# Which engine multiplies in the MLP's norm of the convolution layers: GpSimd or VectorE

## The chip, the cores and the metric

The kernel runs on the 8 cores of one Trainium2 chip. Each core computes one of the 8 samples, with all the weights, and no core waits for another. The metric is the device time of the slowest core in microseconds (us). A core has TensorE (PE; its weight load is PEld), VectorE (DVE), ScalarE (ACT), GpSimd (POOL) and SyncE (SP). Each engine works through its own queue in order, and waits on semaphores for the others.

## The reference

Four layers work on 2048 latent tokens and 256 context tokens of width 1024. Even layers (0, 2) mix by pooling and windowed attention, odd layers (1, 3) by a convolution module. Every layer ends with a squared-ReLU MLP of hidden width 4096. Every sub-layer starts with an RMSNorm and a modulation by a shift and a scale that come from the conditioning vector:

```
def rms_norm(z, g):
    zf = zf * lax.rsqrt(jnp.mean(zf * zf, axis=-1, keepdims=True) + NORM_EPS)
    return (zf * g).astype(z.dtype)
def modulate(z, shift, scale): return z * (1 + scale) + shift
# odd layers
a1, a2 = jnp.split(h @ w_pw1, 2, axis=-1); g = a1 * sigmoid(a2)
y = depthwise_conv(g, width 31) + b_dw
y = LayerNorm(y) * ln_g + ln_b;  out_x = (y * sigmoid(y)) @ w_pw2
x = x + g1 * out_x
x = x + g2 * (square(relu(modulate(rms_norm(x, norm2_g[l]), sh2, sc2) @ w1)) @ w2)
```

The context tokens are carried through layers 0 and 1 only, so layer 1 has five token tiles and layer 3 has four.

## The kernel before, in words

**Data.** The residual stream `X` (float32) and the bfloat16 operand `H` stay in SBUF with channels on the partitions: 8 chunks of 128 channels by 2304 tokens. Tokens are worked in tiles of 512 (four latent tiles, 0 to 3) and one of 256 (the context tile, 4, which comes first). Weights stream from HBM through POOL's DMA queue into ten half buffers (`wh`, `wr`), and are cast to bfloat16 on the way.

**A norm** (`norm`, line 247's recorder issues all of it; in the code its helper `piece` makes the operations) has four steps. ACT squares the tile into `H`. PE sums the squares over the channels by a matrix of ones. ACT takes Ln and Exp of the sums, which gives `RST`, the reciprocal root for each token. Then come eight pieces, one for each chunk of 128 channels, in two halves. The first half writes a float32 buffer `TMP` (two of them in turn), the second half, on ACT, writes the piece of `H`. The first half has two forms already. With `modeng="pool"`, POOL multiplies `X` by `RST`, and ACT then applies the scale (an operand in `AB`, one value for each channel) and the shift. With `modeng="dve"`, DVE does one operation, `X` times the scale times `RST`, and ACT adds only the shift. Before the change the second form is used by the first norms of layer 0 for three of five tiles, and nowhere else. A piece's first half may start when the piece two before it has gone through ACT, because there are two `TMP` buffers.

**A convolution layer** (`conv_mixer`) has three streams of PE units for each tile. A: the first pointwise product with the gate, whose result goes to HBM (`gscratch`). B: the result comes back as shifted copies (`g`), and the depthwise convolution is done by 32-wide matmuls with weights `w` that DVE makes for each chunk (from `ID` and `DWT`); ACT adds the bias (`yb`) and squares it (`ysq`), DVE casts it (`ybf`), and PE sums both over the channels by matrices of ones. After the eighth chunk `ln` computes mean and variance, and eight LayerNorm pieces follow: two DVE operations (`yb` minus the mean, `yb` times the factor) and one on ACT (the swish, written to `H`). C (lines 1049 to 1068): the second pointwise product, added to `X` by DVE. After the eighth C unit of a tile (line 1066) the MLP's norm of this tile is called. The MLP of a tile needs all of its `H`.

**The MLP** works a tile in eight slices of 512 hidden channels: four units of eight matmuls (ACT applies the ReLU into `RB`, DVE squares it into `hid`) and eight units of four matmuls (DVE adds the result times the gate into `X`, the group `X<-ps,MODV,X`).

**The order.** No engine chooses at run time. The program is emitted twice (`emit`): the first pass plans, the second writes the instructions in the planned order. The planner (`Flow.run`) keeps a clock for each engine from fixed costs: a DVE operation costs 0.16 us and 1/960 us for a column, a POOL multiply 0.18 us and 0.0021 us for a column, an ACT operation 0.17 us, 1/1200 us for a column and 0.09 us for each pointer operand. It takes the unit of the first stream whose inputs are ready within 0.25 us; the norm's sums come first, then the layer's C, B and A, and the MLP last. Norm pieces, LayerNorm pieces and squares are side tasks (`later`): each is put on its engine when that engine's clock and the task's inputs allow, the earliest first, and of equal ones the first entered. The costs do not depend on what another engine does at the time.

Of the kernel before, what the change touches and what calls it, by code (L numbers as in the profile page):

```python
# [45 lines left out]
class Sched:  # L46
# [172 lines left out]
    def mm(self, out, lhsT, rhs, start, stop, last, frac=1.0):  # L219
        n = 1  # L220
        for st_, ct in list(rhs.ap)[1:]:
            n *= int(ct)
        self.op("pe", "matmul", (out, lhsT, rhs), {"start": bool(start), "stop": bool(stop)}, [lhsT, rhs], [out],
                max(0.026, n / 2370.0 * frac), inc=last)
# [290 lines left out]
def build():  # L515
# [47 lines left out]
    with ExitStack() as st:  # L563
# [86 lines left out]
        def emit(plan):  # L650
# [60 lines left out]
            def wsl(w2d, c0, c1):  # L711
                return w2d[:, c0:c1].rearrange("(k p) n -> p k n", p=128)
# [196 lines left out]
            def resid(l, oc, n, t0, s, pb):  # L909
                STT(X[:, oc, t0:t0 + n], pb[:, 0:n], gate(l, 0, oc, s), X[:, oc, t0:t0 + n], ALU.mult, ALU.add)  # L910

            def conv_mixer(l, segs, qA, qB, qC):
# [136 lines left out]
                def C(si, j):  # L1049
                    t0, n, s, ti, lo, hi = segs[si]  # L1050
                    oc = j if si % 2 == 0 else (3 - j // 2) * 2 + j % 2

                    def f():
                        pb = bk.take()
                        sx = oc // 2
                        if ("o", sx) not in wh:
                            wh[("o", sx)] = W.get(wsl(pw2[i2], sx * 256, (sx + 1) * 256), 8, 256)
                        sl = wh[("o", sx)][0]
                        co = (oc % 2) * 128
                        for k in range(8):  # L1060
                            mm(pb[:, 0:n], sl[:, k, co:co + 128], H[:, k, t0:t0 + n], k == 0, k == 7, k == 7)
                        resid(l, oc, n, t0, s, pb)
                        if j % 2 == 1 and (j < 4 or si == nseg - 1):
                            W.release(wh.pop(("o", sx)))
                        if j == 7:
                            norm(l, 1, (t0, n, s, ti), QN, ())
                    return Unit(f, needs=(("ln", l, si, 7),), ins=[H[:, 7, t0:t0 + n]], nb=1, tok=("pw2", l, si) if j == 7 else None, ok=lambda: ("o", oc // 2) in wh or any(not b for b in W.busy),
                                wt=lambda: 0.0 if ("o", oc // 2) in wh else W.peek(8, 256))

# [323 lines left out]
            QN = fl.stream(0)  # L1393
# [163 lines left out]
```

How the kernel before makes its waits and increments, by code:

```python
        def run(e, q):  # L242
            for it in q:
                if it[0] == "wait":
                    e.wait_ge(it[1], it[2])
                else:
                    ins = getattr(e, it[1])(*it[2], **it[3])
                    if it[4] is not None:
                        ins.then_inc(it[4], it[5])
```

## Time and profile before

| | us |
|---|---|
| median of 3 runs | 3167.34 (3161.73 to 3167.56) |
| the profiled execution's own time | 3168.62 |
| its span on core 4, the slowest | 3167.0 |
| spans of the 8 cores | 3150.3 to 3167.0, granted clock 0.978 to 0.984 |

The span runs from the core's first to its last instruction. All times below are of core 4 in the profiled execution, in us from the start of the span unless marked ns. "PEclk" or "granted clock" is the share of TensorE's full 2.4 GHz that it was given. Every operation is recorded by one helper, so all rows have the line L247, and groups are told apart by the names of what they write and read: `TMP<-X,RST` is the norm's first half on POOL, `TMP<-X,AB,RST` the one on DVE, `H<-TMP,AB` the second half on ACT, `yb<-yb,mean` and `yb<-yb,var` the LayerNorm piece. Layer 1's convolution stage lies between about 850 and 1250 us, layer 3's between about 2400 and 2750.

### The profile page before, as it was taken

How to read it: one execution, taken by the hardware profiler on the slowest of the kernel's cores; microseconds unless marked ns; L12 is line 12 of the kernel's file. 1: busy time of each engine (PE TensorE's matmuls, PEld its weight loads, DVE VectorE, ACT ScalarE, POOL GpSimd, SP SyncE). 2: the span in 40 equal slices, each digit the busy share in tenths (PEclk: the TensorE clock that was granted, in tenths of full speed). 3: DMA queues.
4: the chain of work that ended last, by engine and by line, in shares of the span. 5: the costliest groups of instructions: out<-in, count | busy, mean ns of one | idle time of the engine just before them, and what ended most of it. 6: DMA issues, size and time to landing. Idle time of an engine off the chain costs nothing.

```text
span 3167.0 us, 50270 instructions; the slowest of 8 cores (3150.3 to 3167.0 us)
## 1 busy us (share of the span) xinstructions
PE 2982.2 (94%) x18160; PEld 1403.1 (44%) x18160; DVE 1822.0 (58%) x2695; ACT 1218.9 (38%) x1923; POOL 475.5 (15%) x438
## 2 busy tenths in 40 slices
PE   2899999999999887999999999999999988999997
PEld 1334545554554333555554334444444433444443
DVE  0554556566655666666666554656564565656666
ACT  3567511111565544111117776111127456321113
POOL 2201400000331213000004105000005022200000
PEclk8899999999999988999999999999999999999998
DMA  9913335442245743435422021453622483132202
GB/s 202 156 23 41 50 46 79 69 63 45 40 93 116 148 83 60 76 59 78 71 31 42 14 41 27 70 85 59 93 41 58 114 159 70 27 54 45 37 14 106
DMA packets 210767, 220.65 MB, mean 70 GB/s; under 512 B 12896, under 2 KB 183392, under 8 KB 210528
## 3 DMA queue, kind: packets, MB, share of 16 engines
q0 software_dynamic: 143136, 147.97, 32.3%
q1 hardware_dynamic: 67392, 69.47, 8.3%
q8 instruction: 153, 2.51, 0.3%
q14 instruction: 86, 0.70, 0.1%
HBM read 347.96 MB, written 17.40 MB: 115 GB/s over the span
## 4 chain that ended last, share of the span: by engine, by line
PE 88%; DMA 4%; DVE 3%; ACT 2%; issue 2%; SPq 0%; another core or an unknown queue 0%; POOL 0%; DVEq 0%; ACTq 0%; POOLq 0%
PE ps L247 88%; DMA wr<-w_mod 2%; DMA wr<-w_in 1%; DVE yb L247 1%; ACT P L247 1%; DMA g<-gscratch 1%; ACT H L247 1%; DVE outb L247 0%; DVE X L247 0%; ACT L247 0%; SPq L247 0%; DMA gscratch<-gst 0%; ACT yb L247 0%; DVE ybf L247 0%; ACT RST L247 0%
## 5 line engine op out<-in xcount | busy, mean ns | idle before, releaser
L247 PE MATMUL ps<-H,wr 128*128 128x512 bf16 (+1 forms) x6624 | 1401.8, 369 | 40.1 <-ACT H L247 22.2
L247 DVE SCALAR_TENSOR_TENSOR X<-ps,MODV,X 128x512 f32<-128x512 f32 (+1 forms) x1296 | 899.2, 718 | 203.9 <-PE ps L247 142.4
L247 PEld LDWEIGHTS ps<-H,wr 128*128 128x128 bf16 x6624 | 644.4, 98 | 750.7 <-issue 67.1
L247 PE MATMUL ps<-hid,wr 128*128 128x512 bf16 (+1 forms) x4608 | 966.3, 368 | 0.0
L247 ACT ACTIVATE RB<-ps 128x512 f32<-128x512 f32 (+1 forms) x648 | 370.0, 573 | 1401.0 <-PE ps L247 1373.7
L247 DVE TENSOR_TENSOR hid<-RB 128x512 bf16<-128x512 f32 (+1 forms) x576 | 391.5, 681 | 644.5 <-ACT RB L247 643.9
L247 PEld LDWEIGHTS ps<-hid,wr 128*128 128x128 bf16 x4608 | 451.1, 98 | 490.3 <-issue 2.2
L247 POOL TENSOR_TENSOR TMP<-X,RST 128x512 f32<-128x512 f32 (+1 forms) x272 | 338.7, 1269 | 473.2 <-ACT RST L247 327.2
L247 ACT ACTIVATE H<-TMP,AB 128x512 bf16<-128x512 f32 (+1 forms) x296 | 222.3, 773 | 96.0 <-POOL TMP L247 76.7
L247 POOL DMA_DIRECT2D wr<-w x64 | 52.8, 825 | 1117.5 <-PE ps L247 1116.8
L247 ACT ACTIVATE P<-ps 128x512 bf16<-128x512 f32 x320 | 166.0, 603 | 61.1 <-PE ps L247 61.0
L247 ACT ACTIVATE H<-X 128x1024 bf16<-128x1024 f32 (+1 forms) x164 | 156.8, 996 | 79.1 <-PE ps L247 47.7
L247 PE MATMUL ps<-g,w 128*32 128x512 bf16 (+1 forms) x2304 | 142.3, 393 | 8.1 <-DMA g<-gscratch 8.0
L247 PE MATMUL ps<-H,wh 128*128 128x512 bf16 (+1 forms) x656 | 139.6, 370 | 1.6 <-ACT H L247 1.0
L247 DVE SCALAR_TENSOR_TENSOR gst<-RB,ps 128x512 bf16<-128x512 f32 (+1 forms) x72 | 46.8, 657 | 135.8 <-PE ps L247 81.2
L247 DVE TENSOR_TENSOR P<-P,MSK 128x1024 bf16<-128x1024 bf16 x60 | 44.1, 735 | 116.2 <-ACT P L247 116.0
L247 POOL DMA_DIRECT2D wr<-w_mod x48 | 42.8, 892 | 442.0 <-PE ps L247 439.7
L247 ACT ACTIVATE yb<-ps,VEC 128x512 f32<-128x512 f32 (+1 forms) x72 | 47.4, 658 | 130.6 <-PE ps L247 130.6
L247 PEld LDWEIGHTS ps<-g,w 128*32 128x32 bf16 x2304 | 58.0, 101 | 87.4 <-issue 50.1
L247 PEld LDWEIGHTS ps<-H,wh 128*128 128x128 bf16 x656 | 64.2, 99 | 73.2 <-issue 6.9
L247 DVE TENSOR_TENSOR w<-ID,DWT 128x1024 bf16<-128x1024 bf16 x72 | 93.9, 1305 | 0.0
L247 PE MATMUL ps<-SC,wr 128*128 128x2 bf16 x1536 | 43.4, 163 | 51.6 <-DMA wr<-w_mod 51.2
(81 smaller groups left out, 1398.6 us busy)
## 6 DMA issues: line engine op xcount, KB each, us to landing
wr<-w POOLq DMA_DIRECT2D x64, 1024.0 KB, 10.5
wr<-w_mod POOLq DMA_DIRECT2D x48, 1024.0 KB, 11.3
g<-gscratch SPq DMA_DIRECT2D x256, 135.0 KB, 3.2
wh<-pw POOLq DMA_DIRECT2D x22, 512.0 KB, 8.8
X<-xT SPq DMA_DIRECT2D x4, 2048.0 KB, 27.0
wr<-pw POOLq DMA_DIRECT2D x8, 1024.0 KB, 9.5
gscratch<-gst SPq DMA_DIRECT2D x64, 128.0 KB, 1.8
outT<-outb SPq DMA_DIRECT2D x4, 2048.0 KB, 7.1
```

The lines of the kernel that those rows point to most:

```text
L247: ins = getattr(e, it[1])(*it[2], **it[3])
```

## The change

The call of the MLP's norm at the end of a tile's C units names the DVE form. Nothing else in the text of the kernel differs. The planner sees other costs, so the order of the instructions may differ from here on.

```diff
@@ -1063,7 +1063,7 @@
                         if j % 2 == 1 and (j < 4 or si == nseg - 1):
                             W.release(wh.pop(("o", sx)))
                         if j == 7:
-                            norm(l, 1, (t0, n, s, ti), QN, ())
+                            norm(l, 1, (t0, n, s, ti), QN, (), modeng="dve")
```

In nine norms (five tiles of layer 1, four of layer 3) each of the eight pieces is now: on DVE `TMP = (X * scale) * RST` in one scalar_tensor_tensor instead of `TMP = X * RST` on POOL, and on ACT `H = TMP + shift` instead of `H = TMP * scale + shift`. The piece's first half is entered as a side task of DVE instead of POOL. The norms of the even layers' MLPs, and the first norm of every layer, are as they were.

## Rows read from the trace of the kernel before

**Rows 1.** The page: busy us of each engine, share of the span, instructions.
```profile
PE 2982.2 (94%) x18160; PEld 1403.1 (44%) x18160; DVE 1822.0 (58%) x2695; ACT 1218.9 (38%) x1923; POOL 475.5 (15%) x438
```

**Rows 2.** Who PE waited for: us in total, times, longest us.
```profile
PE ps L247 <- DVE ybf L247: 31.4, 10, 7.7
PE ps L247 <- ACT H L247: 27.2, 16, 4.7
...
PE ps L247 <- DMA g<-gscratch: 8.0, 4, 2.9
```

**Rows 3.** Busy time by stretch: length, each engine's us, PEclk, DMA share, GB/s.
```profile
1050.00:1280.00 230.00, 195.06 (x1359) 88.90 (x1358) 148.84 (x190) 116.80 (x165) 54.62 (x44) 0.90 0.49 87
2560.00:2780.00 220.00, 197.54 (x1239) 83.74 (x1238) 139.66 (x183) 120.16 (x165) 51.97 (x41) 0.95 0.38 70
```

**Rows 4.** Four kinds of DVE operation: duration in ns, min/median/max; first and last start.
```profile
L247 DVE SCALAR_TENSOR_TENSOR X<-ps,MODV,X x1296: 472/750/754, 270.4 to 3143.0; 128x512 f32<-128x512 f32 x165, 128x256 f32<-128x256 f32 x21
L247 DVE TENSOR_TENSOR yb<-yb,mean x72: 413/684/4189, 921.1 to 2719.1; 128x512 f32<-128x512 f32 x64, 128x256 f32<-128x256 f32 x8
L247 DVE TENSOR_TENSOR yb<-yb,var x72: 424/693/5022, 922.8 to 2719.8; 128x512 f32<-128x512 f32 x64, 128x256 f32<-128x256 f32 x8
L247 DVE TENSOR_TENSOR w<-ID,DWT x72: 1210/1218/2295, 879.8 to 2656.1; 128x1024 bf16<-128x1024 bf16 x72
```

**Rows 5.** Timeline, 1075 to 1110: start, us, engine, operation, [idle before, releaser].
```profile
1077.62 3.81 DVE L247 TENSOR_TENSOR yb<-yb,var 128x512 f32<-128x512 f32 x1
1078.36 2.52 POOL L247 TENSOR_TENSOR TMP<-X,RST 128x512 f32<-128x512 f32 x2
...
1089.21 0.59 PE L247 MATMUL ps<-ybf,ONES 128*128 128x512 bf16 x1 [6.17 <-DVE ybf L247]
```

**Rows 6.** The timeline, 1180 to 1215.
```profile
1200.44 1.75 POOL L247 DMA_DIRECT2D wh<-pw  x2 [24.96 <-PE ps L247]
...
1202.33 5.02 DVE L247 TENSOR_TENSOR yb<-yb,var 128x512 f32<-128x512 f32 x1
1203.07 3.72 POOL L247 TENSOR_TENSOR TMP<-X,RST 128x512 f32<-128x512 f32 x3
...
1205.41 0.59 PE L247 MATMUL ps<-H,wr 128*128 128x512 bf16 x1 [4.73 <-ACT H L247]
```

**Rows 7.** The norm's first half, all of the span: busy us, mean ns, idle before.
```profile
L247 POOL TENSOR_TENSOR TMP<-X,RST 128x512 f32<-128x512 f32 x240 | 315.1, 1337 | 386.7 <-ACT RST L247 249.5 <-ACT H L247 136.9
...
L247 DVE SCALAR_TENSOR_TENSOR TMP<-X,AB,RST 128x512 f32<-128x512 f32 x16 | 11.6, 745 | 2.7 <-ACT H L247 2.7
...
L247 DVE SCALAR_TENSOR_TENSOR TMP<-X,AB,RST 128x256 f32<-128x256 f32 x8 | 3.5, 482 | 0.9 <-ACT H L247 0.9
```

**Rows 8.** By form in 1050 to 1250 (three rows), then in 2550 to 2750.
```profile
L247 DVE TENSOR_TENSOR yb<-yb,var 128x512 f32<-128x512 f32 x24 | 34.7, 1447 | 2.7 <-ACT var L247 0.3
L247 DVE TENSOR_TENSOR yb<-yb,mean 128x512 f32<-128x512 f32 x24 | 21.7, 904 | 0.0
L247 POOL TENSOR_TENSOR TMP<-X,RST 128x512 f32<-128x512 f32 x26 | 36.2, 1406 | 51.0 <-ACT RST L247 25.9 <-ACT H L247 25.1
...
L247 DVE TENSOR_TENSOR yb<-yb,mean 128x512 f32<-128x512 f32 x24 | 22.9, 955 | 0.0
L247 DVE TENSOR_TENSOR yb<-yb,var 128x512 f32<-128x512 f32 x24 | 19.3, 802 | 2.5
L247 DVE TENSOR_TENSOR w<-ID,DWT 128x1024 bf16<-128x1024 bf16 x14 | 19.2, 1370 | 0.0
```

**Rows 9.** ACT's half: DVE's form (100 to 130), POOL's (0 to 60).
```profile
L247 ACT ACTIVATE H<-TMP,AB 128x512 bf16<-128x512 f32 x8 | 5.4, 724 | 0.0
...
L247 ACT ACTIVATE H<-TMP,AB 128x512 bf16<-128x512 f32 x3 | 2.4, 812 | 2.3 <-POOL TMP L247 2.3
```

**Rows 10.** POOL's issues of the `wh<-pw` loads: duration in ns, min/median/max.
```profile
L247 POOL DMA_DIRECT2D wh<-pw x22: 873/883/950, 869.3 to 2730.4; - x22
```

**Rows 11.** The stretch after the wait at 1089, columns as in rows 3.
```profile
1090.00:1094.00 4.00, 4.00 (x34) 1.22 (x34) 3.90 (x5) 1.45 (x3) 1.99 (x1) 0.50 0.45 99
```

## The prediction

> **What bounds the kernel now.** I read the page's busy times first, then who TensorE (PE) waits for, then PE by stage, then DVE and GpSimd (POOL) operation by operation where PE stands still, and last the timeline in front of single waits. PE is the engine that sets the end: it is busy for 2982.2 of 3167.0 us, so 185 us of idle time and the time at the low clock are all that a change off PE can win. DVE is at 58%, POOL at 15% [rows 1]. PE's longest wait is for the first modulation weights at the start, which the change doesn't touch. The next two are 31.4 us for DVE's `ybf` (the cast in front of the LayerNorm sums) and 27.2 us for ACT's `H` (normalised tiles) [rows 2]. By stage they lie in two stretches, the second halves of the two convolution layers. In 1050 to 1280 us PE is busy 195.06 of 230 us, in 2560 to 2780 us 197.54 of 220 us: idle 34.9 + 22.5 = 57.4 us [rows 3]. These are exactly the stretches in which the MLP's norm of a convolution layer runs beside the LayerNorm pieces on DVE.
>
> What the reader should see there is that DVE does not run at its own speed. The LayerNorm multiply takes 693 ns at the median and 5022 ns at most, the subtraction 684 and 4189, the making of the depthwise weights 1218 and 2295. The residual operation, which has one tensor operand in SBUF and one in PSUM, never leaves 750 (754 at most) [rows 4]. At 1077.62 a DVE multiply is 3.81 us long and covers two POOL multiplies beside it; its end falls on theirs, and PE then waits 6.17 us for `ybf`, which stands behind it on DVE [rows 5]. At 1202.33 one is 5.02 us long beside three POOL multiplies, and PE waits 4.73 us for the first `H` piece and again before later ones [rows 6]. So a POOL multiply stops a DVE operation that reads two SBUF tensors.
>
> The order in which instructions are queued was computed beforehand from fixed costs that know nothing of this (0.69 us for a 512-wide DVE operation). PE work that could fill a wait, the MLP of the tiles already normalised, is queued behind it. PE's idle time in the two stretches is thus in large part time that the plan had not booked.
>
> **What is removed.** Eight POOL multiplies in each of nine norms: 5 tiles in layer 1 (one of 256 columns) and 4 in layer 3, 64 of 512 columns and 8 of 256. POOL's 1.34 us apiece [rows 7] is worth nothing itself, since POOL is idle 85% of the time. What counts is the stretch that they put on DVE. In 1050 to 1250 the 24 multiplies take 34.7 us where 24 x 0.693 = 16.6 would do (18.1 too many), the 24 subtractions 21.7 where 16.4 would do (5.3). In 2550 to 2750 it is 22.9 - 16.4 = 6.5, 19.3 - 16.6 = 2.7, and 19.2 - 14 x 1.218 = 2.1 for the weights [rows 4, 8]. Together 34.7 us of unbooked DVE time. It goes whole, because nothing else on POOL in these stages but its DMA issues is left.
>
> **What is added.** The kernel already has this operation in three of its first norms: 745 ns for 512 columns, 482 for 256 [rows 7]. 64 x 0.745 + 8 x 0.482 = 51.5 us of DVE. Of the nine norms, 50 pieces fall into the two measured stretches (26 in the first [rows 8], and 24 in the second by the same pattern): 50 x 0.745 = 37.3 us of DVE put in, 34.7 us taken out. DVE's load there stays what it was (+2.6 us). The difference is that the new load is booked: the plan charges an operation of this kind 0.69 us, so it queues MLP work ahead of a `ybf` that will be late, or gives DVE the pieces later. The cover for the added 37.3 us is that MLP work; if it were not queued there, the cost would be these 37.3 us against the 34.7, so +2.6 us.
>
> **What is moved.** The multiplies leave POOL's queue, and pass its DMA issues. Before 1203 us three issues stand in front of the norm (1200.44 to 1203.07 [rows 6]), about 2.5 us of delay in a place where PE waits for this norm; that delay goes. Issues that stood behind a multiply waiting for ACT come earlier; the list from which [rows 2] come has no wait of PE for the `w` and `pw` loads, so worth 0. SP's queue (the `g` loads and stores) has the same instructions; its order shifts with the plan, and PE waits 8 us for it in all [rows 2], so between -3 and +3 us. ACT still does eight pieces per norm, now with a constant in place of the second pointer operand: 724 ns where the present form takes 812 [rows 9]. That is 64 x 0.088 = 5.6 us off an engine at 38%; taken as 0, between 0 and -1.
>
> **An added wait.** The two TMP buffers now tie DVE to ACT: multiply c waits until ACT has read piece c-2, and behind it on DVE stand `ybf`, the `hid` squares and the residuals, for which PE waits. The trace shows it in the first norms: DVE stands 2.7 + 0.9 = 3.6 us for ACT `H` before 24 such multiplies [rows 7]. For 72 that is 11 us of DVE. Booked by the plan too, so I take 2 us of it on PE; the ends are 0 and 11.
>
> **A rule against it.** POOL's issues of the weight loads take 883 ns at the median and 950 at most with all of today's two-input DVE work beside them [rows 10], so by the rows more such DVE work costs them nothing. The Trainium skill (SBUF — State Buffer, SBUF: two separate sides) makes the two-input DVE operation and the GpSimd instruction exclusive against each other, whichever starts first, and warns that a DMA issued from the GpSimd queue can be starved by DVE. [...] The first half of the rule agrees with the long operations of [rows 5, 6].
>
> **TensorE's clock.** After the longer waits PE runs at a granted clock of 0.50, the 1.2 GHz level: 1090 to 1094 us is one such stretch, after the 6.17 us wait [rows 11]. Four us at half the rate are 2 us lost beyond each wait that closes. There are five such waits in the two stretches, so 10 us at most.
>
> **The sum.** Upper end of the gain: all of the idle time, 57.4, and 10 of clock: 67 us; no reason says that all of it goes, since waits for table loads and for the LayerNorm's own chain are in it. Lower end: the same order of work, +2.6 us. The unbooked stretch bounds what the mechanism explains: 34.7 us. I take 0.6 of it, because one operation's stretch is half of the first wait (3.81 - 0.69 = 3.1 of 6.2 us [rows 5]) and nearly all of the wait at 1205 (5.02 - 0.69 = 4.3 of 4.7 us [rows 6]), while some stretched operations stand before no wait: 21 us. Clock: two waits of the five gone, 4 us. POOL's issues no longer in front of a norm: 2 us. DVE's holds for ACT: -2 us. Together 25 us off the profiled execution's 3168.62 us (span 3167.0 and 1.6 around it), 3143.6. That execution is 1.3 us above the median of 3167.34, so 3142 us.
>
> **Rivals.**
> Rival 1, no difference: DVE gets as much as it loses (37.3 against 34.7 us), and the plan's fill is no better than before because its errors lie elsewhere (ACT's table loads, semaphore delays). For it: 23 us of the 57.4 are not explained by the stretch. Against: the largest single DVE operations (5.02, 4.19, 3.81) stand just before waits. It gives 3168 + 2.6 - 5 (2 of clock, 3 of POOL's issues) = 3163 to 3170.
>
> Rival 2, slower: DVE becomes the late engine in the joint LayerNorm and norm run. All eight LayerNorm pieces (8 x 1.38 = 11 us) are queued in front of the norm's eight (8 x 0.745 = 6 us), in one in-order queue. The next tile's `ybf` comes behind both, and the holds for ACT come on top. It decides where the last tile of a layer has no other MLP work to put in. Price: the full 11 us of holds and 14 us of the 51.5 that find no cover (the 14.2 us by which 51.5 exceeds the 37.3 in the stretches measured, where nothing is given back), less the 7 of clock and issues: +18, 3185 us. For it: PE's waits for `ybf` are already waits for this queue. Against: DVE is idle for more than 80 us of each of the two stretches [rows 3], mostly for PE.
>
> Rival 3, the large gain: the new plan closes nearly all the waits, 3168.6 - 57 = 3112 us less what stays at the DMA: about 3118.
>
> **How the numbers follow.** Forecast (a gain of 10 to 40 us) 0.56, rival 3 0.07, rival 1 0.17, rival 2 0.20. For this kernel 0.2% is 6.3 us, about what a measurement can tell from no change. Faster: 0.56 + 0.07 + a little of rival 1's lower side = 0.65; within 0.2%: 0.16; slower: 0.19. Range 3117 to 3178: down to rival 3, up to the greater part of rival 2. The likeliest case alone has 3128 to 3158.
>
> **What would show it.** In the changed kernel's profile POOL has 200 multiplies and DVE 96 of the TMP kind. The longest LayerNorm operation in the convolution layers should be near 0.7 us, none of 3 to 5 us; if they stay long, the cause was not POOL. PE's wait for `ybf` should fall from 31 us to under 15, PE idle in the two stretches from 57 to about 35, with fewer stretches at 0.50 clock. If the DVE times fall as said and PE's waits don't, the step from stretch to wait is wrong and rival 1 holds. If waits of PE for `ybf` or `hid` grow, with DVE waiting for ACT `H` by more than 10 us, it is rival 2.

## The result, and the profile after

The changed kernel takes 3154.09 us at the median, the kernel before 3165.32 beside it. The ratio is 0.9972, 95% interval 0.9960 to 0.9984: 9 us gained (5 to 13), where 25 were forecast. The medians are over all 18 executions of each kernel, and every ratio in this document is over those in which neither half of the chip ran slower at a lower clock. The sign was right and the time lies near the upper edge of the likeliest case's own range, but the gain is about a third of the 25. The profiled execution spans 3148.4 us.

The page of the changed kernel, busy times as in [rows 1]:

```profile
PE 2954.2 (94%) x17846; PEld 1403.1 (45%) x18160; DVE 1823.5 (58%) x2767; ACT 1214.9 (39%) x1923; POOL 379.1 (12%) x366
```

POOL has lost its 72 multiplies and 96 us, DVE has gained 72 and is as busy as before: what it got, it had lost in stretched operations. PE shows 17846 of its 18160 matmuls on this core, so its busy time is read some 23 us too low (core 7 of the same execution has all 18160 records and 2976.9 us).

The waits are misread on such a core too: in the kernel before, the two cores that lack records show 10 to 13 us of waits for `ybf` and 35 to 36 for `H`, the six complete ones 31 to 34 and 27 to 28. So PE's waits and idle time after the change are read on core 7, which has all records in the runs that are compared here, and are set beside core 7 before.

Durations of the LayerNorm's operations after, as in [rows 4], then by form (busy us, mean ns); the last two lines are of before:

```profile
L247 DVE TENSOR_TENSOR yb<-yb,mean x72: 410/684/1509, 917.0 to 2696.1; 128x512 f32<-128x512 f32 x64, 128x256 f32<-128x256 f32 x8
L247 DVE TENSOR_TENSOR yb<-yb,var x72: 424/692/1304, 918.6 to 2696.9; 128x512 f32<-128x512 f32 x64, 128x256 f32<-128x256 f32 x8
```

```profile
L247 DVE SCALAR_TENSOR_TENSOR TMP<-X,AB,RST 128x512 f32<-128x512 f32 x80 | 57.8, 744 | 3.9 <-ACT H L247 3.9
L247 DVE TENSOR_TENSOR yb<-yb,var 128x512 f32<-128x512 f32 x64 | 44.3, 692 | 7.0 <-DVE yb L247 0.5
L247 DVE TENSOR_TENSOR yb<-yb,mean 128x512 f32<-128x512 f32 x64 | 43.7, 683 | 0.0
```

```profile
L247 DVE TENSOR_TENSOR yb<-yb,var 128x512 f32<-128x512 f32 x64 | 65.1, 1017 | 7.2 <-DVE yb L247 0.5 <-ACT var L247 0.3
L247 DVE TENSOR_TENSOR yb<-yb,mean 128x512 f32<-128x512 f32 x64 | 55.6, 868 | 0.0
```

No operation of 3 to 5 us is left; the two longest (1509 and 1304 ns, at 917 and 919 us) stand beside a multiply of the layer's first norm, which is still on POOL. The 512-wide ones lost 65.1 + 55.6 - 44.3 - 43.7 = 32.7 us of stretch. Who PE waits for on core 7, before:

```profile
PE ps L247 <- DVE ybf L247: 33.3, 11, 7.7
PE ps L247 <- ACT H L247: 27.1, 16, 4.7
PE ps L247 <- DMA g<-gscratch: 5.4, 4, 2.6
```

The same after, and then the two stretches after, as in [rows 3] but on core 7:

```profile
PE ps L247 <- ACT H L247: 24.0, 21, 3.6
PE ps L247 <- DMA g<-gscratch: 17.6, 7, 5.4
PE ps L247 <- DVE ybf L247: 12.1, 10, 4.9
```

```profile
1050.00:1280.00 230.00, 208.72 (x1493) 97.13 (x1486) 153.89 (x241) 117.96 (x169) 12.03 (x14) 0.95 0.50 88
2560.00:2780.00 220.00, 195.23 (x1203) 82.42 (x1196) 148.36 (x218) 104.42 (x149) 7.65 (x9) 0.95 0.36 64
```

The wait for `ybf` fell by 21.2 us and that for ACT's `H` by 3.1. The waits for the `g` loads rose by 12.2. Half of what the two gave is left: 65.8 us for the three together have become 53.7. PE's idle time in the two stretches is 46.0 us on core 7 (59.6 there before, 57.4 on core 4), and the clock of the first is 0.95 (0.91 before on this core).

### The profile page after: what moved, and what is told of

The parts are those of the page before. It is cut to its first block, busy times and chain, and to the rows that moved or that the text cites. A ratio compares the mean times of both kernels' runs of the same rounds, so it can differ in the third digit from the quotient of the medians.

```text
span 3148.4 us, 49975 instructions; the slowest of 8 cores (3140.4 to 3148.4 us)
## 1 busy us (share of the span) xinstructions
PE 2954.2 (94%) x17846; PEld 1403.1 (45%) x18160; DVE 1823.5 (58%) x2767; ACT 1214.9 (39%) x1923; POOL 379.1 (12%) x366
## 3 DMA queue, kind: packets, MB, share of 16 engines
q8 instruction: 153, 2.51, 0.3%
## 4 chain that ended last, share of the span: by engine, by line
PE 87%; DMA 5%; ACT 3%; DVE 3%; issue 2%; SPq 0%; another core or an unknown queue 0%; DVEq 0%; POOL 0%; ACTq 0%; POOLq 0%
PE ps L247 87%; DMA wr<-w_mod 2%; DMA wr<-w_in 1%; DMA g<-gscratch 1%; ACT H L247 1%; ACT P L247 1%; DVE yb L247 1%; DVE X L247 1%; DVE outb L247 0%; SPq L247 0%; ACT L247 0%; DVE TMP L247 0%; DMA gscratch<-gst 0%; ACT yb L247 0%; ACT RST L247 0%
## 5 line engine op out<-in xcount | busy, mean ns | idle before, releaser
L247 PE MATMUL ps<-H,wr 128*128 128x512 bf16 (+1 forms) x6478 | 1385.2, 368 | 38.3 <-DMA wr<-w_in 14.7
L247 PE MATMUL ps<-hid,wr 128*128 128x512 bf16 (+1 forms) x4512 | 956.1, 367 | 5.1
L247 POOL TENSOR_TENSOR TMP<-X,RST 128x512 f32<-128x512 f32 (+1 forms) x200 | 242.9, 1239 | 320.9 <-ACT RST L247 236.4
L247 ACT ACTIVATE H<-TMP,AB 128x512 bf16<-128x512 f32 (+1 forms) x296 | 215.7, 751 | 117.0 <-DVE TMP L247 60.7
L247 PE MATMUL ps<-H,wh 128*128 128x512 bf16 (+1 forms) x643 | 143.4, 376 | 12.2 <-ACT H L247 10.3
```

The costliest lines, as they stand in the source:

```text
L247: ins = getattr(e, it[1])(*it[2], **it[3])
```

## The experiments

Theory A: the stretch is real and about as large as predicted, but the DVE time put in is not free, because DVE is the engine that PE waits for there. Theory B: the stretch was worth less. Theory C: the new order, not DVE's time, is what took the rest back. The expectations below letter their theories anew each time. All ratios are to the kernel before; 0.1% is 3.2 us. Runs whose order is made anew and runs that keep an order are told apart at the end: only the latter turned out to isolate one part.

### The swap alone, and the multiply taken away

**e1_old_order.** The order is computed (the pass in which `plan` is None) with the multiplies on POOL and carried out with them on DVE: the order of PE, ACT and SP is that of before, and the trace shows them in the same sequence.

```diff
-norm(l, 1, (t0, n, s, ti), QN, ())
+norm(l, 1, (t0, n, s, ti), QN, (), modeng="pool" if plan is None else "dve")
```

> The order of PE, ACT and SP is that of the kernel before (the plan is made with the POOL form), but the 72 multiplies are done by DVE at the places where POOL had them in the plan. This takes the new plan away and keeps the engine swap. Theory A (the gain comes from DVE no longer being stretched, the plan adds little): about as fast as the change, 3150 to 3158 us, LayerNorm operations at 0.69 us. Rival B (the swap alone gives nothing, since 51 us go on DVE and some 42 come off; the new plan gave the 11 us): 3162 to 3168 us, with PE's waits for ybf still above 20 us. Rival C (the changed order cost what the swap had won): faster than the change, 3135 to 3148 us.

Measured: 0.9966 (0.9945 to 0.9987), 11 us (4 to 17). The swap by itself gives the gain. PE's waits on core 7:

```profile
PE ps L247 <- ACT H L247: 23.3, 17, 3.6
PE ps L247 <- DVE ybf L247: 21.3, 9, 6.2
PE ps L247 <- DMA g<-gscratch: 13.8, 8, 3.7
```

The wait for `ybf` falls from 33.3 to 21.3 us only. Because the order is the same, one place can be laid beside [rows 5]. The timeline of e1, where before a 3.81 us operation stood in front of a 6.17 us wait for `ybf`:

```profile
1077.59 0.74 DVE L247 SCALAR_TENSOR_TENSOR TMP<-X,AB,RST 128x512 f32<-128x512 f32 x1
1078.25 0.68 DVE L247 TENSOR_TENSOR yb<-yb,mean 128x512 f32<-128x512 f32 x1
1079.04 0.69 DVE L247 TENSOR_TENSOR yb<-yb,var 128x512 f32<-128x512 f32 x1
1079.99 0.74 DVE L247 SCALAR_TENSOR_TENSOR TMP<-X,AB,RST 128x512 f32<-128x512 f32 x1
...
1086.34 0.38 PE L247 MATMUL ps<-ybf,ONES 128*128 128x512 bf16 x1 [2.70 <-DVE ybf L247]
...
1091.65 0.96 PE L247 MATMUL ps<-g,w 128*32 128x512 bf16 x5 [2.34 <-DMA g<-gscratch]
```

The stretch is gone. In its place stand the added multiplies, 0.75 us each between the LayerNorm's pieces, and `ybf` still comes 2.70 us late. Then the `g` load, which the old wait had covered, is late by 2.34.

**e3_no_multiply.** The 72 multiplies are left out in both making the order and carrying it out; ACT reads X, so the tiles aren't normalised.

```diff
...
+if modeng == "none":
+    return                      # first half
...
+    tb = X[:, c, t0:t0 + n]     # second half: ACT's input
...
```

> The changed kernel with the first half of the nine norms left out on every engine: ACT makes its piece of H from X directly, so these tiles are not normalised. Neither POOL's stretch nor DVE's 51.5 us are there. It bounds what the multiplies still cost in the changed kernel. Theory A (the waits that took the place of the old ones are the LayerNorm chain and the g loads, not the added DVE work): within 4 us of the change, 3148 to 3156 us. Rival (the 51.5 us on DVE, and ACT waiting for them, took back the rest of the expected gain): 3130 to 3142 us, PE's wait for ACT H well below 36 us.

Measured: 0.9923 (0.9894 to 0.9951), so 0.49% or 15 us below the changed kernel, in an order made anew. The DVE time is not hidden; e15 below repeats this in the changed kernel's own order.

**e4_pool_fill.** The kernel before, but POOL writes TMP with two memsets and reads nothing (the values are constants); ACT's work and what it waits for are those of before. The order is not: the planner has the memsets' costs, and at 200 of the 18160 places in PE's queue of weight loads another one stands than before, about as many as between the kernel before and the changed one (196).

```diff
-TT(tb, X[:, c, t0:t0 + n], rst, ALU.mult, eng="pool")
+MS(tb, 0.5, eng="pool")
+MS(tb, 0.5, eng="pool")
```

> The kernel before, but in the nine norms POOL fills TMP twice with a constant instead of multiplying, so its time on POOL and the order stay close and POOL reads nothing from SBUF (the norm's result is not used; H of these tiles gets a constant). If the stretch of DVE's two-input operations comes from POOL reading SBUF: LayerNorm operations at 0.68 to 0.70 us at most, PE's wait for ybf under 12 us, 3140 to 3155 us. If it comes from POOL being busy at all: operations of 1.5 to 5 us stay, 3162 to 3170 us.

Measured: 0.9933 (0.9907 to 0.9959), 21 us (13 to 29) for the end of the contention together with whatever the new order brought; what part the order has is not shown. PE's wait for `ybf` is 18.9 us, where under 12 were expected. The operations of e4, durations as in [rows 4], and a stretch of its timeline:

```profile
L247 DVE TENSOR_TENSOR yb<-yb,var x72: 425/692/1305, 921.1 to 2696.4; 128x512 f32<-128x512 f32 x64, 128x256 f32<-128x256 f32 x8
L247 POOL MEMSET TMP<- x144: 311/524/801, 957.8 to 2732.0; 128x512 f32 x128, 128x256 f32 x16
```

```profile
1193.35 0.69 DVE L247 TENSOR_TENSOR yb<-yb,mean 128x512 f32<-128x512 f32 x1
1193.44 4.52 POOL L247 MEMSET TMP<- 128x512 f32 x8
1194.14 0.69 DVE L247 TENSOR_TENSOR yb<-yb,var 128x512 f32<-128x512 f32 x1
1194.75 0.69 DVE L247 TENSOR_TENSOR yb<-yb,mean 128x512 f32<-128x512 f32 x1
```

Eight memsets in a row run beside DVE's two-input operations, and neither is longer for it. So POOL's busy time isn't what stretches DVE. What a multiply does and a memset doesn't is read SBUF, here two tensors; that one read is enough was not tried.

**e6_plan_knows.** The kernel before, whose order is computed with the exclusion in it: a DVE and a POOL operation with two SBUF inputs never run together.

```diff
...
+if two and en in ("dve", "pool"):       # two: neither input is in PSUM
+    start = max(start, self.lock["pool" if en == "dve" else "dve"])
+    self.lock[en] = start + cost
...
```

> The kernel before, but the planner knows that a POOL multiply and a DVE operation with two SBUF inputs exclude each other: each starts, in its clocks, after the other's end. Nothing moves to another engine. Theory (PE's waits were unbooked time, so booking them is enough): 3145 to 3158 us, DVE operations still stretched to 1.5 us and more but PE's wait for ybf under 15 us. Rival (the order matters little, the DVE time itself does): 3160 to 3170 us, PE's waits in the two stretches still near 50 us.

Measured: 1.0002 (0.9984 to 1.0021), with `ybf` waits of 33.7 us. Booking the stretch gained nothing in this order. It is one order, and a very different one (2262 places differ, counted as for e4), and orders alone move the time by more than this run could show (see below). So it gives the prediction's difference between booked and unbooked DVE time no support, and does not refute it.

### The order, and the multiply doubled

**e2_order_with_pool.** The other half of e1: the order of the changed kernel, carried out on POOL.

```diff
+norm(l, 1, (t0, n, s, ti), QN, (), modeng="dve" if plan is None else "pool")
```

> The order of the changed kernel (its plan is made with the multiplies on DVE), but carried out with the multiplies on GpSimd as before. Theory A (the gain comes from the end of the stretch on DVE, the order is worth about nothing): the stretched operations of 3 to 6 us are back and the time is that of the kernel before or worse, ratio 0.999 to 1.003. Theory B (the order made for the DVE form is part of the gain): ratio 0.997 or under.

Measured: 0.9969 (0.9958 to 0.9980), the same as the changed kernel. This contradicted theory A as I had put it: either half of the change, the engine or the order, gives the whole gain, and the two don't add. The forms of e2, busy us and mean ns, and its timeline in the place of [rows 6], say how. (The profile is of core 0, which lacks matmul records; DVE's and POOL's lines are complete.)

```profile
L247 DVE TENSOR_TENSOR yb<-yb,var 128x512 f32<-128x512 f32 x64 | 53.2, 831 | 7.0 <-DVE yb L247 0.5
L247 DVE TENSOR_TENSOR yb<-yb,mean 128x512 f32<-128x512 f32 x64 | 47.0, 734 | 0.0
```

```profile
1193.54 3.87 DVE L247 TENSOR_TENSOR yb<-yb,var 128x512 f32<-128x512 f32 x1
1194.34 2.51 POOL L247 TENSOR_TENSOR TMP<-X,RST 128x512 f32<-128x512 f32 x2
...
1202.31 0.69 DVE L247 TENSOR_TENSOR yb<-yb,var 128x512 f32<-128x512 f32 x1
...
1207.55 4.95 POOL L247 TENSOR_TENSOR TMP<-X,RST 128x512 f32<-128x512 f32 x4 [10.70 <-ACT H L247]
```

This order puts the LayerNorm's `H` pieces on ACT ahead of the norm's, so POOL does two multiplies, stands 10.70 us for ACT, and does the rest when DVE is through with its LayerNorm. The stretch is 53.2 + 47.0 - 88.0 = 12.2 us instead of 32.7. There was less left for the swap to remove. PE's waits of e2 on core 7:

```profile
PE ps L247 <- ACT H L247: 26.8, 19, 5.9
PE ps L247 <- DVE ybf L247: 17.0, 8, 4.3
PE ps L247 <- DMA g<-gscratch: 10.2, 8, 2.3
```

The order alone shortens the wait for `ybf` as much as the swap alone does, with the multiplies still on POOL.

**e5_multiply_twice.** The changed kernel, each of the 72 multiplies issued twice, with the order made for it.

```diff
+for _ in range(2 if twice else 1):
     STT(tb, X[:, c, t0:t0 + n], abv(lb, nrm, 0, c, s), rst, ALU.mult, ALU.mult)
```

> The changed kernel with each of the 72 multiplies on DVE issued twice (same output, same buffers): 51.5 us more of DVE, known to the plan, nothing else. Theory A (DVE time in these stages costs about a quarter of itself on PE, because DVE with its chain to ACT is what PE waits for there): the slope is that of the kernel with the multiplies left out, 12 to 15 us per 51.5, or steeper since the slack is used up first: 3166 to 3180, ratio to the kernel before 1.000 to 1.005. Theory B (the multiplies cost through their wait for ACT and their place, not by their time): a doubled one adds little, under 6 us, 3154 to 3160, ratio 0.996 to 0.999. Theory C (what the prediction held, the plan hides booked DVE time): 3154, ratio 0.997.

Measured: 1.0034 (1.0015 to 1.0053): +0.62%, 20 us for 51.5 us of DVE, within the range expected of theory A; the order is again a new one.

**e9_four_tmp.** Four TMP buffers in bf16 instead of two in f32; `(c - 2)` becomes `(c - 4)` in what a multiply waits for.

```diff
-TMP2 = [fix("TMP%d" % i, [128, 512], F32) for i in range(2)]
+TMP2 = [fix("TMP%d" % i, [128, 512], BF16) for i in range(4)]
```

> The changed kernel with four TMP buffers in bf16 in place of two in f32 (the same bytes), so that a multiply waits for ACT's piece c-4 and not c-2; the GpSimd norms get them too, and the product is rounded to bf16. Theory A (what the multiplies cost is mostly DVE's time and the chain's length): DVE's idle time in front of the 80 multiplies (3.9 us) goes, the time moves by under 3 us, ratio 0.996 to 0.998. Theory B (the hold of DVE by ACT is what eats the gain): PE's wait for ACT H (36 us) falls by 8 us or more, ratio 0.993 to 0.995.

Measured: 0.9953 (0.9940 to 0.9967), between the two expectations. On core 7 PE's wait for `H` is 19.8 us instead of 24.0, that for `ybf` 13.0 instead of 12.1 and that for `g` 15.4 instead of 17.6, and the order is a new one. DVE's hold by ACT before the multiplies, 3.9 us in the changed kernel, is gone; what that is worth this run doesn't decide.

**e8_all_norms_dve.** The other norms go to DVE too.

```diff
+if l or nrm:
+    modeng = "dve"
```

> The changed kernel with the remaining 25 norms (all but the first of layer 0, which is on DVE for most tiles as it is) on DVE as well; GpSimd keeps transfers and its other few operations. Theory A (a multiply on DVE costs PE time where DVE is on the way, a multiply on GpSimd costs only where DVE runs two-input operations beside it): outside the stretches with LayerNorm there is little of either, so between -5 and +8 us against the changed kernel: 3149 to 3162, ratio 0.996 to 1.000. Theory B (contention costs everywhere and DVE time nothing): ratio 0.994 or under. Theory C (DVE time costs a quarter of itself everywhere): 25 x 8 x 0.745 = 149 us of DVE, +35 us, ratio 1.008.

Measured: 0.9955 (0.9942 to 0.9967), DVE at 1915.4 us. 174.0 us of 512-wide multiplies are on DVE there, and the 35 us that a price everywhere would add (theory C) are not to be seen: the kernel is 40 us below that expectation, more than orders scatter. That fits a price paid only where PE waits for DVE.

### How much the order is worth by itself

The plan is a list of choices by computed times, so a small change of a cost redraws it. These kernels change one figure of the plan and no engine. e11 (before) and e12 (after) take 0.18, e19 (before) and e20 (after) 0.15; e14 (before) charges POOL more.

```diff
-return 0.16 + n / (1920.0 if fast else 960.0)
+return 0.18 + n / (1920.0 if fast else 960.0)      # e11, e12; 0.15 in e19, e20
...
-c = dcost(n, fast) if eng == "dve" else 0.18 + n * 0.0021
+c = dcost(n, fast) if eng == "dve" else 0.18 + n * 0.0026      # e14
```

> The kernel before, with the plan charging each DVE operation 0.02 us more (0.18 + n/960 in place of 0.16 + n/960). Engines and work are those of before, only the computed order differs. The order made for the DVE form gave 0.9969 with the multiplies still on GpSimd. Theory L (that was luck of the order, which any small change of the plan's numbers redraws): this one moves by 5 us or more in either direction, outside 0.9985 to 1.0015. Theory M (it was what the plan knew of DVE's load that moved the multiplies apart): this one stays within 0.9985 to 1.0015, with the operations of 3 to 6 us as before.

> The kernel before, with the plan charging a GpSimd multiply of 512 columns 1.51 us in place of 1.255 (measured 1.337). Theory M (multiplies that the plan sets farther apart, or later, stretch DVE less): the stretch of the 128 LayerNorm operations falls below the 32.6 us of before and the time with it, ratio 0.996 to 0.999. Theory L (luck): the time moves without the stretch, or the stretch without the time.

> The changed kernel with the same 0.02 us more in the plan's charge for each DVE operation. Theory L (luck of the order of some 10 us in each plan): outside 0.9957 to 0.9987, the interval of the changed kernel. Theory M: within it.

> The kernel before, with the plan charging each DVE operation 0.01 us less (0.15 in place of 0.16). If orders of this form scatter by some 10 to 20 us and that of the kernel before is a good one (the two other tries gave 1.0071 and 1.0038): 1.001 to 1.007. If lower charges make better orders: under 1.0.

> The changed kernel with the same 0.01 us less. The swap by itself was worth 11, -1, 8 and 12 us in four fixed orders; with both orders remade I expect this kernel below the GpSimd form at the same figure by 5 to 20 us, so 0.997 to 1.001 against the kernel before.

| the plan's DVE figure | before | after | the change gives |
|---|---|---|---|
| 0.16 | 1 | 0.9972 (0.9960 to 0.9984) | 9 us |
| 0.18 | 1.0071 (1.0045 to 1.0096) | 0.9996 (0.9986 to 1.0005) | 24 us |
| 0.15 | 0.9980 (0.9963 to 0.9997) | 0.9942 (0.9917 to 0.9966) | 12 us |
| 0.16, POOL 1.51 | 1.0038 (1.0024 to 1.0052) | | |

e11, e14 and e12 lie outside the bounds that I had given for an order that matters little, and e14's time moved without its stretch (65.5 + 56.7 us for the LayerNorm's two groups, about as before). Of e19's two expectations the one for "lower charges make better orders" (under 1.0) came out; e20 is faster than its range, though its 12 us below e19 are within the 5 to 20 expected. Theory L (luck of the order) holds in so far as the order counts: with the same engines, orders of the form before lie between 0.998 and 1.0071, and those of the form after between 0.9942 and 0.9996. Such a spread, 17 to 29 us, is larger than the 9 us in question. The sign of the change is the same at all three figures. Both forms get slower from 0.15 over 0.16 to 0.18; whether a lower figure makes better orders, or three draws happened to fall so, stays open. The place of e11's loss is a `ybf` wait, in the list of PE's waits:

```profile
PE ps L247 <- DVE ybf L247: 54.2, 12, 13.0
```

It was 31.4 us, 7.7 at most, before [rows 2] (both cores have all records), with 31.1 us of stretch in both groups together, hardly less than the 32.7 before.

**e13_all_dve_four_tmp** is e8 and e9 together.

> The two versions that came out a little lower than the changed kernel, together: all norms but the first of layer 0 on DVE, and four TMP buffers in bf16. If their gains (0.9955 and 0.9953 against 0.9972) are real and separate, 0.9935 to 0.9945; if both are luck of the order, anything from 0.995 to 0.998. In either case below the kernel before and not above the changed one by more than 0.1%.

Measured: 0.9986 (0.9976 to 0.9996), above both of its parts. Their small gains over the changed kernel can't be told from luck of the order, and it missed the last expectation by 0.04%.

### The order held fixed

So only comparisons within one order are left to price the parts. e15 and e16 are the changed kernel's order with the multiply left out (output as in e3) and doubled when it is carried out. e17 is e12's order on POOL, e18 is e11's on DVE.

```diff
+norm(..., modeng="dve" if plan is None else "none")     # e15
+norm(..., modeng="dve", twice=plan is not None)         # e16
+norm(..., modeng="dve" if plan is None else "pool")     # e17, plan at 0.18
+norm(..., modeng="pool" if plan is None else "dve")     # e18, plan at 0.18
```

> The order of the changed kernel, instruction for instruction, with the 72 multiplies left out when it is carried out (ACT reads X directly, the tiles are not normalised; DVE has 51.5 us less). Theory A (the DVE time of the multiplies costs about a quarter of itself): the same as with the plan remade, 0.9923, that is 12 to 15 us under the changed kernel. Theory L (that figure was partly the order's): 0.995 to 0.997, 0 to 7 us under it.

> The order of the changed kernel, each of the 72 multiplies done twice when it is carried out (51.5 us more of DVE, not known to the plan). Theory A (a quarter to four tenths of DVE's added time reaches PE): 1.000 to 1.004, like the 1.0034 with the plan remade. Theory L (that figure was partly the order's): 0.998 to 1.000. Being unknown to the plan it might also cost more, up to the whole 51.5 us: 1.013.

> The order of the run with 0.02 us more per DVE operation in the plan (DVE form), carried out with the multiplies on GpSimd. The same order with DVE was 0.9996. If the swap is worth the 34.7 us of stretch times 0.6 less what DVE's added time costs, 8 to 12 us in any order: 1.002 to 1.004. If it is worth nothing in an order that was made for the DVE form, as 0.9969 against 0.9972 says for the first such order: 0.999 to 1.001.

> The order of the kernel before with 0.02 us more per DVE operation in the plan (GpSimd form), carried out with the multiplies on DVE. The same order with GpSimd was 1.0071, with a wait for ybf of 54 us in place of 31. If the swap is worth 8 to 12 us in any order made for the GpSimd form: 1.003 to 1.0045. If it is worth what the stretch costs in that order (ybf waits are 23 us longer there): 0.998 to 1.001.

Multiplies in the changed kernel's order: none 0.9931 (0.9914 to 0.9948, from two executions), once 0.9972, twice 1.0028 (1.0013 to 1.0043). The traces show PE's matmuls in one and the same sequence in e2, e16 and the changed kernel, and the weight loads in one sequence in e15 too. The first 51.5 us of DVE time cost 0.41%, 13 us (6 to 20); the second 0.56%, 18 us (12 to 24). Theory L is out for these two, theory A stands. Two limits: leaving the multiply out also takes a step out of the chain from `RST` to `H`, so 13 us is the price of the step with its DVE time, and the POOL form of the same order (e2, 0.9969) costs 12 us over none as well. And a doubled multiply keeps DVE 1.60 us where a single one keeps it 0.75 (both copies write one buffer), so the second copy is somewhat more than 51.5 us. The two stretches of e15, then of e16, on core 7:

```profile
1050.00:1280.00 230.00, 209.42 (x1475) 97.84 (x1474) 134.50 (x210) 115.33 (x169) 12.03 (x14) 0.95 0.52 91
2560.00:2780.00 220.00, 200.76 (x1193) 86.20 (x1194) 131.73 (x191) 101.49 (x148) 6.65 (x8) 0.96 0.39 69
```

```profile
1050.00:1280.00 230.00, 204.06 (x1445) 94.79 (x1443) 173.40 (x270) 112.88 (x163) 11.27 (x13) 0.95 0.49 88
2560.00:2780.00 220.00, 183.50 (x1075) 75.70 (x1076) 159.14 (x232) 99.73 (x140) 5.02 (x6) 0.89 0.31 57
```

PE's waits in us on core 7, which has all records in all six runs, and its idle time in the two stretches:

| order | multiplies on | run | `ybf` | `H` | `g` | idle in the two stretches |
|---|---|---|---|---|---|---|
| before | POOL | before | 33.3 | 27.1 | 5.4 | 59.6 |
| before | DVE | e1 | 21.3 | 23.3 | 13.8 | 49.3 |
| changed kernel | POOL | e2 | 17.0 | 26.8 | 10.2 | 48.8 |
| changed kernel | DVE | changed kernel | 12.1 | 24.0 | 17.6 | 46.0 |
| changed kernel | none | e15 | 11.6 | 19.7 | 16.2 | 39.8 |
| changed kernel | DVE, twice | e16 | 17.3 | 36.2 | 15.0 | 62.4 |

The first copy lengthens mainly the wait for `H`, the second both `H` and `ybf`. The `g` wait is long in every row but the first, with the multiplies or without: it grows where the `ybf` wait is shorter. (In e12 and e11, whose `ybf` waits are 32.3 and 54.2 us, it is 1.9 and 2.6.) All the while DVE is idle for 147.8 us of the 450 in the changed kernel and for 117.5 in e16: idle time of an engine in a stretch does not say that more work on it is free. Where it costs is seen in e16's timeline after 2679 us (core 0; core 7 shows the same waits):

```profile
2680.09 0.59 PE L247 MATMUL ps<-H,wr 128*128 128x512 bf16 x1 [2.80 <-ACT H L247]
...
2681.50 3.12 DVE L247 SCALAR_TENSOR_TENSOR TMP<-X,AB,RST 128x512 f32<-128x512 f32 x4
2684.06 0.59 PE L247 MATMUL ps<-H,wr 128*128 128x512 bf16 x1 [2.33 <-ACT H L247]
...
2685.93 3.12 DVE L247 SCALAR_TENSOR_TENSOR TMP<-X,AB,RST 128x512 f32<-128x512 f32 x4
2688.49 0.59 PE L247 MATMUL ps<-H,wr 128*128 128x512 bf16 x1 [2.33 <-ACT H L247]
```

PE takes the normalised tile piece by piece as it comes from DVE through ACT, and has nothing else queued. The wait is booked to ACT `H`, but the pace is DVE's.

The swap in four fixed orders, with the 512-wide LayerNorm operations' stretch when the multiplies are on POOL:

| order | stretch on POOL | POOL | DVE | the swap |
|---|---|---|---|---|
| before | 32.7 us | 1 | 0.9966 | -11 us |
| e11 | 31.1 us | 1.0071 | 1.0034 | -12 us |
| changed kernel | 12.2 us | 0.9969 | 0.9972 | +1 us |
| e12 | 8.0 us | 1.0021 | 0.9996 | -8 us |

The mean is -7.4 us. Each single one is good to some 5 to 9 us (the intervals of both sides), the mean to about 3. The two orders with the large stretch gain most. But a fixed price of 13 us against a saving that follows the stretch (21 us for 32.7) does not fit the other two: it would have the changed kernel's order lose 5 us and e12's lose 8, where they lost 1 and gained 8. So neither the price nor the saving for each us of stretch carries over from one order to another, and e12's 8 us stay unexplained.

## Why the prediction was wrong

**What bounds the kernel, and the stretch: right.** The maxima fell from 5022 and 4189 ns to 1304 and 1509, POOL has 200 multiplies and DVE 96, and the wait for `ybf` is under 15 us. e4 ties the stretch to POOL's reads. In size nothing speaks against it: the prediction had -21 us for it and -4 for the clock, and e4 measured 21 (13 to 29) with the clock's share and that of a new order in it. But the prediction's sign, `ybf` under 15 us, owes a part to the order: with the order held the swap left 21.3 us of it (e1).

**What is added: the step that failed.** "The cover for the added 37.3 us is that MLP work", because "the new load is booked". The term stood at 0; it measured 13 us (6 to 20) with the order held fixed (e15; 15 with the order remade, e3). -21 + 13 = -8 us, and 9 were gained (11 in e1); the bounds of both terms are wide, so this sum agrees rather than proves. PE's idle time in the two stretches went to 46 us, not to about 35.

The reason given, booking, found no support. The swap that the plan did not know of gained 11 us (e1), the one that it knew of 9. Telling the plan of the stretch gained nothing (e6). A second 51.5 us not known to the plan cost 18 us (e16), known to it 20 (e5). As each new order is one draw from orders that differ by 17 to 29 us, a small use of booking is not excluded; the full cover that the prediction took is. What the traces show is DVE's time in front of `ybf` and of the `H` pieces. The prediction's other case, "the same order of work, +2.6 us", set a us of stretch equal to a us of added work; e1 is that case, and it gained 11 us (4 to 17). It is not a choice between a full price and none, but a quarter to a third of DVE's added time, paid where DVE or the ACT pieces behind it are what PE waits for.

**What is late next: not priced.** It said that TMP's holds would cost 2 us. DVE stood only 3.9 us for ACT `H` before its 80 multiplies of 512 columns, so the hold itself is as small as that. What came instead were the `g` loads, +12.2 us on core 7, which the prediction had put between -3 and +3. e1 shows one such load behind the wait that closed, and e4 and e15, which have no multiply on DVE in these norms, have the long `g` wait too (14.1 and 16.2 us). So it is not a price of the multiplies, and it limits what any cure of the `ybf` wait can bring. The wait for `H` did not grow.

**POOL's issues: right in what doesn't happen.** The 22 `wh<-pw` issues took 882 ns at the median and 946 at most after, with 72 more two-input operations on DVE, against 883 and 950 [rows 10]. The warning of the Trainium skill (SBUF — State Buffer, SBUF: two separate sides) that DVE can starve such issues is for DVE operations in a 2-port performance mode. The prediction left that condition out, and no run here was made to test it.

**The order: not seen.** The prediction let the new plan find cover, as if its order could only help. Within one form, orders alone moved the kernel by 0.5% and 0.9%. The same change gave 9, 24 and 12 us at three figures of the plan. So the 9 us of this one comparison are partly luck of two orders; the sign is not, being the same in all three and in three of the four fixed orders. Of rival 1, its statement that the plan's errors lie elsewhere fits e6; its time was 9 us or more too high. Rival 2's mechanism was at work in part: of its terms, the multiplies' time cost 13 us and the holds nearly nothing (11 predicted). That its 14 us is close to 13 is luck, since it was worked out for the pieces outside the two stretches alone. Rival 3 would have needed the `H` waits to close as well, and the `g` waits not to grow.

## What to carry to other kernels

Moving work off an engine whose reads stall another removes the stall, and puts its own time there: price that time by a run in a fixed order (a quarter to a third of it here), not by the engine's total idle time, and don't count it as free because a schedule has booked it. Where the order is computed, a change redraws it; run the change in the old order, and the old form in the new order, before a difference under 1% is put down to either. When a wait closes, look for the transfer that it had covered. Before two lists of waits are compared, see that both traces have all their records: on a core that lacked 1.7% of its matmuls, 20 us of waits stood under another name.

The fastest kernel of the study that still normalises every tile is e20, the changed kernel with the plan's figure at 0.15: 0.9942 (0.9917 to 0.9966) against the kernel before, where the changed kernel has 0.9972 (0.9960 to 0.9984). The intervals just overlap, and since its cause is the order, not a part of the kernel, nothing in these runs says that the figure would help elsewhere.

## What the runs showed of the hardware

- As e4 shows, a POOL operation that only writes doesn't stall DVE's two-input operations: eight memsets of 128x512 f32 in 4.52 us beside `yb` operations of 0.68 and 0.69 us. A multiply of the same size with two SBUF inputs does: 3.87 us for one DVE operation beside two multiplies of 2.51 us together (e2), 5.02 beside three of 3.72 [rows 6]. The DVE operation waits through multiplies that follow each other without a gap. The Trainium skill (SBUF — State Buffer, Who interferes with whom) limits the contention to GpSimd instructions that read SBUF; the trace agrees.
- How much DVE is stretched depends on how the two queues lie in time, not only on their load: POOL did the same 272 multiplies in the kernel before and in e2, and the stretch was 32.7 us in one and 12.2 in the other.
- DVE multiplies of 128x512 with nothing between them overlap at their ends: one takes 0.75 us, two into different buffers 1.41. In e16, where each is done twice into the same buffer, two take 1.60 and four 3.12.
- DVE's busy time is 1781.7 us with POOL's multiplies replaced by memsets (e4), 1822.0 with the multiplies on POOL and 1823.5 with them on DVE: 40 us of stretch were exchanged for 42 us of work.
